# Expert blocks of 128 slots with the tokens stationary, three steps in flight, and rows added up in the output

## The edit

A step takes one block of 128 slots, and there are 15 units, so 47 steps. For gate and up the tokens are the stationary operand and the 512 weight columns move; the product then needs a transpose before the down projection, which is done one step later. Rows are gathered four steps ahead, three transposed blocks are kept, and weight pieces come in the order g, u, then d of the step before. The middle activations are written to the output, each step's rows are added there by the scatter's DMA, each scatter waiting for the one before, and the closing pass is gone. In the heads, the second query group is issued a turn later, and `TURNS` is changed.

```diff
-CAP = 256
-N_UNIT = 7
-NBLK = 2 * N_EXP + 2 * N_UNIT
+CAP = 128
+N_UNIT = 15
+NBLK = N_EXP + N_UNIT
...
-        TURNS = "tmtmtmttmttm" + "".join("ttt" + ("m" if j < 10 else "") for j in range(10)) + "tt"
+        TURNS = "tmtmtmtmttmttm" + "tttm" * 9 + "ttttt"
...
                 query_sums(0)
+                yield
                 queries(1)
...
-                    sp.dma_start(out=xmid_d[m * 128:(m + 1) * 128, :], in_=xb[m % 2])...
+                    sp.dma_start(out=out_d[m * 128:(m + 1) * 128, :], in_=xb[m % 2])...
...
-            if e % 4 == 3 and e // 4 < N_UNIT:
-                steps.append(("u", e // 4))
+            if e % 2 and e // 2 >= 1:
+                steps.append(("u", e // 2 - 1))
...
         def scatter_pool(g, s):
-            for blk in range(2):
-                g.wait_ge(*W("v_moe", "y", s, blk, 3))
-                g.indirect_dma_start(out=y_d, ...)
+            g.wait_ge(*W("v_moe", "y", s, 3))
+            if s:
+                g.wait_ge(*W("ysc%d" % ((s - 1) % NY), s - 1))
+            g.indirect_dma_start(out=out_d, out_offset=bass.IndirectOffsetOnAxis(ap=tabs[:, place(s), 0:1], axis=0),
+                                 in_=yb[s % NY], in_offset=None, bounds_check=bound["x"], oob_is_err=False, compute_op=ALU.add)...
...
             for s in range(NS):
+                gather_pool(g, s + 4)
+                for k in [(s, "g"), (s, "u")] + ([(s - 1, "d")] if s else []):
+                    weights_pool(g, at_piece[k] + NR)
                 if s:
                     scatter_pool(g, s - 1)
-                weights_pool(g, NR + 3 * s)
-                weights_pool(g, NR + 3 * s + 1)
-                gather_pool(g, s + 3)
-                weights_pool(g, NR + 3 * s + 2)
...
-                    for j in range(2):
-                        b = take(pe)
-                        for h in range(2):
-                            for kc in range(KC):
-                                fc = 2 * j + h
-                                i = pe.matmul(bank(b)[:, h * CAP:(h + 1) * CAP], w[:, kc, fc * 128:(fc + 1) * 128], xgT[s % 2][:, kc, :], ...)
+                    b = take(pe)
+                    for kc in range(KC):
+                        if k == "g" and kc % 8 == 0:
+                            pe.wait_ge(*W("a_moe", "tr", s, kc // 8))
+                        i = pe.matmul(bank(b), xgT[s % 3][:, kc, :], w[:, kc, :], start=(kc == 0), stop=(kc == KC - 1))
+                if s:
+                    down_pe(pe, s - 1)
+                tokens_pe(pe, s + 2)
+                b = take(pe)
+                pe.wait_ge(*W("v_moe", "u", s))
+                for fc in range(4):
+                    i = pe.transpose(bank(b, BF16)[:, fc * 128:(fc + 1) * 128], sg[s % 2][:, fc * 128:(fc + 1) * 128], ident_b)
...
-        def final_dve(v):
-            for tb in range(8):
-                ...
```

More of the change, by code:

```diff
@@ L150, in build @@
         rtc = A.get(64, F32)
-        two_e, first8, unit7, pj4 = rtc[:, 0:32], rtc[:, 32:40], rtc[:, 40:47], rtc[:, 48:52]
+        one_e, first8, unit_n, pj4 = rtc[:, 0:32], rtc[:, 32:40], rtc[:, 40:55], rtc[:, 56:60]
         rec = A.get(64, I32, shape=[2, 8, 4])
@@ L1556, in queries, with query_norms @@
                     v.tensor_tensor(qt1, qt1, qt2, ALU.add).then_inc(*I("v_at", "t", hh, tg))
+                def query_norms(tg):
+                    sl = slice(tg * 512, (tg + 1) * 512)
                     v.wait_ge(*W("a_at", "r", hh, tg))
@@ L1562, in queries @@
                     v.tensor_tensor(qrT[:, sl], qt1, qr_[0:64, :], ALU.mult).then_inc(*I("v_at", "q", hh, tg))
[L1564 to L1568, removed]
+                for tg in range(2):
+                    queries(tg)
+                    yield
+                    query_norms(tg)
+                    yield
                 for kg in range(4):
@@ L1701, in wout_sp @@
                     sp.wait_ge(*W("v_wo", "x", m, 3))
-                    sp.dma_start(out=xmid_d[m * 128:(m + 1) * 128, :], in_=xb[m % 2]).then_inc(*J("xmid%d" % (m % 2), m))
+                    sp.dma_start(out=out_d[m * 128:(m + 1) * 128, :], in_=xb[m % 2]).then_inc(*J("xmid%d" % (m % 2), m))
                     sp.wait_ge(*W("a_wo", "xs", m))
@@ L1797, in build @@
                                             ("w1", 8), ("sel", 512), ("prod", 512), ("rank", 256), ("r", 16), ("q", 16), ("fit", 16),
-                                            ("in", 16), ("over", 16), ("units", 32), ("uend", 32), ("ublk", 32), ("ucmp", 224), ("eu", 7))}
+                                            ("in", 16), ("over", 16), ("units", 32), ("uend", 32), ("ublk", 32), ("ucmp", N_UNIT * 32), ("eu", N_UNIT))}
         marks = A.get(256, BF16, shape=[8, 32])
@@ L1891, in route_dve @@
             v.tensor_scalar(r["units"], cnt, float(CAP), None, ALU.is_gt).then_inc(*I(vs, "units", 1))
-            for n in (2, 3):
+            for n in range(2, 8):
                 v.wait_ge(*W(vs, "units", n - 1))
@@ L1895, in route_dve @@
             stood[vs, ("ranked",)] = count[vs]
-            v.wait_ge(*W(vs, "units", 3))
+            v.wait_ge(*W(vs, "units", 7))
             v.tensor_tensor_scan(r["uend"], r["units"], r["units"], C_ZERO, ALU.add, ALU.max).then_inc(*I(vs, "uend"))
@@ L1900, in route_dve @@
             v.wait_ge(*W(vs, "ublk0"))
-            v.tensor_scalar(r["ublk"], r["ublk"], 2.0, float(2 * N_EXP - 2), ALU.mult, ALU.add).then_inc(*I(vs, "ublk"))
+            v.tensor_scalar(r["ublk"], r["ublk"], float(N_EXP - 1), None, ALU.add).then_inc(*I(vs, "ublk"))
             sel2 = r["sel"].rearrange("p (k t e) -> p k t e", k=2, e=32)
@@ L1907, in route_dve @@
                 v.tensor_tensor(prod[:, k], sel2[:, k], r["rank"].rearrange("p (t e) -> p t e", e=32), ALU.mult).then_inc(*I(vs, "prod", "r", k))
-            for name, row, nxt in (("r", None, two_e), ("in", None, r["ublk"]), ("over", None, None)):
+            for name, row, nxt in (("r", None, one_e), ("in", None, r["ublk"]), ("over", None, None)):
                 v.wait_ge(*W(vs, "prod", name, 1))
@@ L1920, in route_dve @@
             v.wait_ge(*W(vs, "sum", "over"))
-            v.tensor_scalar(r["fit"], r["q"], 2.0, None, ALU.is_lt).then_inc(*I(vs, "fit"))
+            v.tensor_scalar(r["fit"], r["q"], 1.0, None, ALU.is_lt).then_inc(*I(vs, "fit"))
             v.scalar_tensor_tensor(r["r"], r["q"], -128.0, r["r"], ALU.mult, ALU.add).then_inc(*I(vs, "p"))
@@ L1956, in build @@
             steps.append(("e", e))
-            if e % 4 == 3 and e // 4 < N_UNIT:
-                steps.append(("u", e // 4))
+            if e % 2 and e // 2 >= 1:
+                steps.append(("u", e // 2 - 1))
         NS = len(steps)
+        assert NS == NBLK
         A.top = moe_top
+        NX, NY, NR = 5, 5, 7
         gt_m_bc = A.get(D, F32)
[L1962 to L1965, removed]
+        xg = [A.get(D, BF16) for _ in range(4)]
+        xgT = [A.get(KC * 128, BF16, shape=[KC, 128]) for _ in range(3)]
+        sg = [A.get(512, BF16) for _ in range(2)]
+        hTm = [A.get(512, BF16, shape=[4, 128]) for _ in range(2)]
+        yb = [A.get(D, F32) for _ in range(3)]
         assert A.top <= r1_top
-        NR = 7
         A.top = r1_top
@@ L1972, in build, with place @@
         ring += [A.get(8192, BF16) for _ in range(3)]
-        yb.append([A.get(D, F32)])
+        yb.append(A.get(D, F32))
+        xg.append(A.get(D, BF16))
         assert A.top <= SBUF_BYTES
         A.top = pw_top
-        yb[1].append(A.get(D, F32))
+        yb.append(A.get(D, F32))
         ring.append(A.get(8192, BF16))
         assert A.top <= wout_top
-        KIND = "gud"
-        def place(s, blk):
+        pieces = []
+        for s in range(NS + 1):
+            pieces += ([(s, "g"), (s, "u")] if s < NS else []) + ([(s - 1, "d")] if s else [])
+        at_piece = {x: i for i, x in enumerate(pieces)}
+        def place(s):
             k, n = steps[s]
-            return 2 * n + blk if k == "e" else 2 * N_EXP + 2 * n + blk
+            return n if k == "e" else N_EXP + n
         def weights_pool(g, i):
-            s, n = divmod(i, 3)
-            if s >= NS:
+            if i >= len(pieces):
                 return
+            s, kind = pieces[i]
+            n = "gud".index(kind)
             slot = i % NR
             if i >= NR:
-                g.wait_ge(*W("pe_moe", KIND[(i - NR) % 3], (i - NR) // 3))
+                was, k = pieces[i - NR]
+                g.wait_ge(*W("pe_moe", k, was))
             k, at = steps[s]
@@ L2006, in gather_pool @@
                 return
-            if s >= 2:
-                g.wait_ge(*W("pe_moe", "tr", s - 2))
-            for blk in range(2):
-                g.indirect_dma_start(out=xg[s % 2][blk], out_offset=None, in_=xs_d,
-                                     in_offset=bass.IndirectOffsetOnAxis(ap=tabs[:, place(s, blk), 0:1], axis=0),
-                                     bounds_check=bound["x"], oob_is_err=False).then_inc(*J("xg%d%d" % (s % 2, blk), s))
-        def scatter_pool(g, s):
```

(187 more changed lines are left out.)

4 lines of the change are left out of this document (1 added, 3 removed).

## The program it belongs to

```python
x = x + gt_a * hybrid_mixer(h, ...)
h = rmsnorm(x, norm_ffn_g) * (1.0 + sc_m) + sh_m
# hier_moe: best of 4 groups, then the best TOP_K = 2 of its 8 experts; 32 experts in all
weights = g_w[:, None] * top_p / jnp.sum(top_p, axis=-1, keepdims=True)
for each group's slice sl of the experts:
    hg = jnp.einsum('td,edf->tef', t, w_gate_e[sl])      # 2048 -> 512
    hu = jnp.einsum('td,edf->tef', t, w_up_e[sl])
    act = jax.nn.silu(hg) * hu * comb[:, sl, None]
    out = out + jnp.einsum('tef,efd->td', act, w_down_e[sl])
x = x + gt_m * out
```

## The kernel as it stood

| | before |
|---|---|
| time, median of 3 (lowest, highest) | 3450.95 us (3447.53, 3567.18) |
| profiled execution: time, span of the slowest core | 3436.14 us, 3434.6 us |
| PE, PEld, DVE, ACT, POOL busy | 73%, 40%, 30%, 30%, 14% |
| DMA packets, data, mean rate | 157160, 545.81 MB, 159 GB/s |
| software queue, each of the 8 cores | 140976 packets, 455.87 MB |
| PE in the chain that ended last | 52%, DMA 21% |

### Profiler output for the unedited kernel

How to read it: one execution, slowest core, us unless ns; L and a number is a source line. 1 busy time by engine, 2 the same in 40 slices (tenths; PEclk the granted TensorE clock), 3 DMA queues, 4 the chain that set the end, 5 groups by cost and what they waited for, 6 DMA issues and landing times.

```text
span 3434.6 us, 42028 instructions; the slowest of 8 cores (3408.7 to 3434.6 us)
## 1 busy us (share of the span) xinstructions
PE 2496.7 (73%) x15089; PEld 1387.3 (40%) x15256; DVE 1032.8 (30%) x1856; ACT 1039.0 (30%) x1804; POOL 476.6 (14%) x641
## 2 busy tenths in 40 slices
PE   3345883577677777777489997728878989999970
PEld 1112441233323232332134443316656766767750
DVE  3422442322322323332211123442212223232324
ACT  0311212235446445644411111203323333333320
POOL 1000000100000000000001100023222332333300
PEclk8667996788888788888699998858989999999995
DMA  9854868697999999999979985378999999999979
GB/s 159 183 90 67 147 124 177 100 113 104 125 116 128 124 120 120 127 125 113 112 103 125 124 114 144 115 186 190 210 231 232 224 219 230 224 225 232 217 209 327
DMA packets 157160, 545.81 MB, mean 159 GB/s; under 512 B 47904, under 2 KB 112032, under 8 KB 127968
## 3 DMA queue, kind: packets, MB, share of 16 engines
q0 software_dynamic: 140976, 455.87, 78.6%
q1 hardware_dynamic: 14832, 78.86, 7.9%
q10 hardware_dynamic: 1152, 8.39, 0.6%
HBM read 942.58 MB, written 203.73 MB: 334 GB/s over the span
## 4 chain that ended last, share of the span: by engine, by line
PE 52%; DMA 21%; ACT 10%; DVE 6%; issue 5%; another core or an unknown queue 3%; POOL 1%; ACTq 0%; DVEq 0%; SPq 0%; POOLq 0%
PE ps L501 22%; PE ps L2080 11%; DMA big<-D_w_ada 4%; DMA big<-D_xs,big 4%; ACT big L2111 4%; DMA big<-D_w_pab 3%; PE ps L1715 3%; DMA D_y<-big 3%; PE ps L329 2%; PE ps L2094 2%; DMA big<-D_y 2%; PE ps L1461 2%; PE ps L1446 2%; DMA big<-D_w_up_e 1%
## 5 line engine op out<-in xcount | busy, mean ns | idle before, releaser
L501 PE MATMUL ps<-big 128*128 128x512 bf16 (+3 forms) x3823 | 879.9, 388 | 181.4 <-DVE big L1560 88.6
L501 PEld LDWEIGHTS ps<-big 128*128 128x128 bf16 (+2 forms) x3904 | 378.8, 101 | 655.9 <-issue 258.5
L2080 PE MATMUL ps<-big 128*128 128x256 bf16 x4992 | 566.8, 276 | 48.8 <-DVE big L2146 23.3
L2080 PEld LDWEIGHTS ps<-big 128*128 128x128 bf16 x4992 | 493.2, 99 | 125.4 <-issue 57.0
L2111 ACT ACTIVATE big<-ps,big 128x256 bf16<-128x256 bf16 x624 | 288.9, 599 | 373.4 <-PE ps L2060 370.9
L2146 DVE SCALAR_TENSOR_TENSOR big<-ps,big 128x512 f32<-128x512 f32 x312 | 224.0, 748 | 240.1 <-DMA D_y<-big 140.7
L2094 PE MATMUL ps<-big 128*128 128x512 bf16 x1209 | 275.0, 380 | 15.2 <-ACT big L2111 9.5
L2139 DVE TENSOR_TENSOR big<-ps,big 128x512 bf16<-128x512 f32 x78 | 54.0, 692 | 529.6 <-PE ps L2080 498.8
L2094 PEld LDWEIGHTS ps<-big 128*128 128x128 bf16 x1248 | 118.5, 98 | 161.1 <-issue 33.0
L1533 ACT ACTIVATE big<-ps,big 128x512 bf16<-128x512 f32 x224 | 138.5, 638 | 79.4 <-PE ps L1446 79.4
L329 PE MATMUL ps<-big 128*1 128x512 bf16 x256 | 81.6, 490 | 104.8 <-DMA big<-D_w_ada 104.5
(11 more groups left out here) (317 smaller groups left out, 2415.4 us busy)
## 6 DMA issues: line engine op xcount, KB each, us to landing
big<-D_w_ada POOLq DMA_DIRECT2D x24, 2048.0 KB, 16.0
D_bf_up<-D_w_up_e POOLq DMA_DIRECT2D x16, 2048.0 KB, 76.0
D_bf_gate<-D_w_gate_e POOLq DMA_DIRECT2D x16, 2048.0 KB, 83.4
D_bf_down<-D_w_down_e POOLq DMA_DIRECT2D x16, 2048.0 KB, 74.2
big<-D_w_gate_e POOLq DMA_DIRECT2D x16, 2048.0 KB
big<-D_bf_up POOLq DMA_DIRECT2D x16, 2048.0 KB
big<-D_w_down_e POOLq DMA_DIRECT2D x16, 2048.0 KB
big<-D_bf_gate POOLq DMA_DIRECT2D x16, 2048.0 KB
```

The costliest lines, as they stand in the source:

```text
L501: i = pe.matmul(bank(b)[0:m, 0:n], w[:, kc, m0:m0 + m], rhs[:, kc, t0:t0 + n], start=(kc == 0), stop=(kc == nk - 1))
L2080: i = pe.matmul(bank(b)[:, h * CAP:(h + 1) * CAP], w[:, kc, fc * 128:(fc + 1) * 128], xgT[s % 2][:, kc, :], start=(kc == 0), stop=(kc == K ...
```

## Forecast, written ahead of the run

The prediction took PE and the DMA queues to be balanced in the expert stage. Its terms summed as 3451 - 40 + 110 + 25 - 90 - 35 = 3421, given as 3420 us, range 3330 to 3515.

## Measured

Slower: a run takes 4.0% more time than it did.

| | before | after |
|---|---|---|
| time, median | 3449.24 us | 3583.72 us |
| ratio, 95% interval | 1 | 1.0395 (1.0371 to 1.0419) |
| software queue, by core | 455.87 MB on all 8 | 462.13 to 493.55 MB |
| span, by core | 3408.7 to 3434.6 us | 3409.0 to 3583.3 us |

The account below looks back on a forecast made before the run.

Parts of the forecast that it names:

- the number of units: Expert stage: two to four experts on the slowest core pass 128 rows, 36 us each, about 110 us added.
- The adding: Expert stage's scatters: adding in the output reads it back as well, about 25 us added.
- Halving the matmul work: Expert stage, gate and up: work halves per step, but DMA holds the path too, so only 40 us saved.
- The closing pass: End of the kernel, 3330 to 3440 us: the pass goes, a last scatter stays, 90 us saved.
- The heads: Heads' matmuls: PE idles 88.6 us for the query norms; a later second query wins back some 35 us.
- The way to the other side: Expert stage: five or more overflow steps on one core, mutually waiting scatters: about 3530 us; chance 0.17 (slower by over 2%).

## Review

### Why the prediction was wrong

The main cause of the 135 us loss is the weight traffic of the spare steps (units), which take what overflows an expert's block. With blocks of 128 slots the fullest core fetched the weights of 7 units where it fetched those of 1 before, and each fetch puts another 6.29 MB into DMA queues that have no room (DMA share 1.00 to 1.02 from 2500 to 2900 us on that core). With the units' fetches alone switched off, the changed kernel took 3307.6 us on a chip where the kernel before took 3415.0 us, and by the ratio it was 3.4% faster (2.6 to 4.1%) instead of 4% slower: 252 us for 7 units, 36 us each. With 6 more units fetched by the kernel before, that one took 220 us longer, 37 us each.

- **The step that failed: the number of units.** The forecast said that cores 4 and 0 moved identical bytes, so no expert passed 256 rows, and that two to four experts of the slowest core would pass 128. Equal bytes only say equal counts. The count was one on every core (455.87 MB, and 449.56 MB with no unit fetched): one expert did pass 256 rows. It became 2 to 7. To read the count off a trace it takes a base without any fetched unit, or the small packets that unfetched units leave (1536 under 512 B each: 47904 of them before, 38688 with six more units fetched). The price per unit, 36 us, came out right (34 to 37 measured), with some luck: 12 us a piece was taken, not worked out, from a landing time of 16.0 us. The term was 110 us and should have been 6 x 36 = 216, which by itself brings the forecast's sum to 3527 us, past the end of its range.
- **The adding was under-priced.** It was put at 25 us, worked out from 16.8 MB at 239 GB/s. That division gives 70 us; the "slack" taken off it had no row behind it. With plain scatters the time fell by 62 us (some 30 to either side) with the units fetched, and by 54 to 62 us without, where the wait for the scatter before was taken out too. So about 58 us.
- **Halving the matmul work brought little, as forecast.** The credit was 40 us because DMA shares the path. With one unit fetched, as before, the changed kernel would take 3333 us (0.9663 of 3449) plus 36, so 80 us less than the kernel before. The closing pass, the heads and the adding make 85 + 18 - 58 = 45 us of that, and some 35 us remain for the loop. This is a difference of measured terms and no run of its own, and the interval of the ratio alone moves it by 25 us either way: small is shown, 40 is not. The matmuls' own time did not halve either: a step's gate and up went from 14.5 to 9.4 us.
- **The closing pass** was put at 90 us and saved about 85: 96 us from last matmul to end became 10.
- **The heads** were put at 35 us and gave 15 to 22 in a run of that part alone: the norms' wait fell from 88.6 to 47.9 us, but waits for two weight loads grew by 31 us. The matmuls' idle time fell by 10 us in all, and their busy time by 21 us.
- **The way to the other side**, to about 3530 us, named five or more units and scatters that wait for each other. The first came true. The second did not matter with plain scatters: a kernel whose scatters wait 603 us for each other took 3487.0 us, and without those waits 3484.6 and 3507.6 us. With adding scatters the wait was never taken out by itself, so what it costs there is part of the 58 us.

With these terms the forecast's sum is 3449 - 35 + 216 + 58 - 85 - 18 = 3585 us, and 3583.72 was measured. The agreement proves nothing, since the 35 us are what the other terms left over. Of the terms that went wrong the units' is the largest, 106 us too small, then the adding's, 33 us too small, and the heads', 17 us too large.

### What to carry to other kernels

Where the queues are full, count the bytes that each step really fetches, per core, before the matmul columns that it saves. A smaller block halves the columns but raises the number of experts that need the same weights a second time, and the fullest core sets the time. Take such counts from the data or from a run with none of them, never from the fact that all cores agree.

Adding in the output by DMA reads the rows back as well; price those bytes without a discount (here 16.8 MB at 239 GB/s make 70 us, and some 58 were measured). A wait of 603 us on the engine that only issues DMAs cost nothing here while the DMA share stood at 1.0, so look at the DMA share over the wait before removing it.

### What the runs showed of the hardware

- A used unit costs 34 to 37 us of full queues for 6.29 MB written as bf16, 12.58 MB read as float. By the 36 us between the changed kernel with and without its units' fetches that is 12.58 / 36 = 349 GB/s read, an estimate. The Trainium skill, HBM Reference, section Specifications (TRN2), gives about 358 GB/s per core when both cores of a pair stream. The 349 GB/s are near it; no run here varied the pair, so that this limit is the cause isn't shown.
- The DMA share does not show the rate in the profile's GB/s: 1.0 at 193 to 197 GB/s with seven units and adding, 0.96 to 0.98 at 214 to 215 with adding alone, 1.0 at 229 to 232 with neither. Part of that may be the counting: core 6 carries 493.55 MB with adding scatters and 493.54 MB with plain ones, so what the adding reads back is not in the MB, and a cast piece counts with the bytes written, half of those read.
- Adding makes GpSimd's issue longer, 1636 ns against about 1030 ns for a plain indirect scatter (median 1032 ns in the run with plain chained scatters). With plain scatters the wait for the scatter before costs no time here. The Trainium skill, DMA: Bandwidth & Descriptors, section Rules for kernel authors, says why it can't just be dropped with adding: a write that lands between an accumulate's read and its write is lost, so one waits for the earlier DMA's semaphore. No run here shows that.
- PE's granted clock was 0.72 to 0.73 in stretches where it was busy 42 to 48%, against 1.00 before at 94% busy (2940 to 3040 us).
- The profile page's line of HBM traffic reads 1001.76 MB with seven units fetched and with none, so it doesn't follow what an indirect load really moves. The queue's own MB do.
